# Hybrid trunk: scores woven between transposes and copied by ScalarE, part 2's sums beside the norm, six refills

## The edit

1. The eight score products stand in the loop over the eight transpose groups: group j (from 2 on) is followed by score j - 2; scores 6 and 7 come after the loop. Two steps are woven behind each group and behind each of the two last scores (before: one behind each group, two or one behind each score). The wait for all sixteen silus moves up, behind the second group. The scores use ScalarE's banks, and ScalarE stores them by a plain copy, without the triangle; above the diagonal the head's exponential is 0.
2. REFILL has six heads, 5, 9, 13, 17, 21 and 26, so head 26 leaves units 40, 41 and 42 ready.
3. Part 2's sums for layers 1 to 3 leave the down projection and stand in the first norm of their layer, behind the sum of squares; VectorE reads them after its part of the norm.

```diff
--- before.py
+++ after.py
@@ -41,7 +41,7 @@
 NADA = 24
 EARLY = 4
 WOVEN = 4
-REFILL = (5, 12, 19, 26)
+REFILL = (5, 9, 13, 17, 21, 26)
 BEFORE_SUMS = max(EARLY + 1, WOVEN + 2)
 FIRST_UNITS = 3
 MIXER_REDUCED = {8: 2, 10: 3, 13: 4}
@@ -290,7 +290,7 @@
 
         def ffn_reduced(l):
 
-            return list(zip((2, 4, 6, 8, 11, 16), ffn_parts(l)))
+            return [(k, part) for k, part in zip((2, 4, 6, 8, 11, 16), ffn_parts(l)) if part[1] != 2]
 
         def load_ffn(l):
             pending = [(pl, 4 * m + k) for pl, m in ffn_parts(l) for k in range(4)]
@@ -618,6 +618,8 @@
                     if j < 3:
                         return
                     close_bank("act", last)
+                    if l and which == 0:
+                        reduce_part(l, 2)
                     norms[0] += 1
                     count["which"] = which
                     if (l, which) == (1, 0):
@@ -677,6 +679,12 @@
                     place["step"] += steps
                 weave(12)
                 pe.wait_ge(xbc_silu, 16 * o + 8)
+
+                def score(g):
+
+                    b = open_bank("act")
+                    mm(b[:, 0:256], xbcT[:, 16 + g, 0:P], xbcT[:, 24 + g, :])
+                    close_bank("act", mm(b[:, 256:384], xbcT[:, 16 + g, P:S], xbcT[:, 24 + g, P:S]))
                 for j in range(8):
                     b = open_bank("dve")
                     for tt in range(TT):
@@ -685,16 +693,15 @@
                     close_bank("dve", last)
                     if j == 1:
                         running_sums(dtv[:, 4], M_H, 1 if o == 0 else 3)
+                        pe.wait_ge(xbc_silu, 16 * o + 16)
+                    if j >= 2:
+                        score(j - 2)
                     if j == 5:
                         rows_at = sum_rows(m_pieces, 1 + o * 2)
-                    weave(1)
-                note(("score", o))
-                pe.wait_ge(xbc_silu, 16 * o + 16)
-                for g in range(M_G):
-                    b = open_bank("dve")
-                    mm(b[:, 0:256], xbcT[:, 16 + g, 0:P], xbcT[:, 24 + g, :])
-                    close_bank("dve", mm(b[:, 256:384], xbcT[:, 16 + g, P:S], xbcT[:, 24 + g, P:S]))
-                    weave(2 if g < 4 else 1)
+                    weave(2)
+                for g in (6, 7):
+                    score(g)
+                    weave(2)
                 note(("head", o))
                 for h in range(M_H + 4):
                     if h < M_H:
@@ -1382,9 +1389,6 @@
                         stream(f0 + 36)
                     if j == 7:
                         stream(f0 + 37)
-                for g in range(M_G):
-                    b = take()
-                    give(V.tensor_tensor(scT[:, g, :], b[:, 0:384], upto[:, :], ALU.mult))
                 a0 = mark[("head", o)][0]
 
                 def pair_out(p):
@@ -1644,6 +1648,8 @@
             reduced_part(0, 1)
             for l in range(DEPTH):
                 norm(l, 0)
+                if l:
+                    reduced_part(l, 2)
                 if l % 3 == 0:
                     mamba(l // 3)
                 elif l % 3 == 1:
@@ -1809,6 +1815,9 @@
                 silu(15)
                 log_exp_table()
 
+                for g in range(M_G):
+                    b = take()
+                    give(A(scT[:, g, :], b[:, 0:384], ACT.Copy))
                 for h in range(M_H):
                     b = take()
                     if h == 0:
```

## What the kernel has to compute

```python
for i in range(DEPTH):                       # DEPTH = 4
    mod = (cond @ ada_w[i] + ada_b[i])       # six parts of 1024: sh1, sc1, gt1, sh2, sc2, gt2
    h = rms_norm(x, norm1_w[i]) * (1 + sc1) + sh1
    y = mamba2 (i = 0, 3), rwkv7 (i = 1) or fox (i = 2) of h
    x = x + (1 + gt1) * y
    h = rms_norm(x, norm2_w[i]) * (1 + sc2) + sh2
    x = x + (1 + gt2) * ((silu(h @ w1) * (h @ w3)) @ w2)
```

## The kernel as it stood

| | us |
|---|---|
| median of 3 runs | 1894.96 (1892.52 to 1897.79) |
| profiled execution, its own time | 1888.21 |
| its span | 1886.2 |
| TensorE busy | 1741.3 (92%) |
| VectorE busy | 1308.3 (69%) |
| ScalarE busy | 860.5 (46%) |
| mean granted TensorE clock | 0.969 |

### Profiler output for the unedited kernel

One profiled execution on the slowest core, in us unless ns is written; L12 is line 12 of the kernel. 1 busy time (PEld: TensorE's weight loads), 2 busy tenths in 40 slices (PEclk: granted clock), 3 DMA queues, 4 the chain that ended last, 5 costly groups with the idle time before them and its releaser, 6 DMA issues.

```text
span 1886.2 us, 37923 instructions
## 1 busy us (share of the span) xinstructions
PE 1741.3 (92%) x16237; PEld 1641.6 (87%) x16237; DVE 1308.3 (69%) x1880; ACT 860.5 (46%) x1195; POOL 21.6 (1%) x62
## 2 busy tenths in 40 slices
PE   4998889999969987879999899899999999999999
PEld 3997688999948867569999888799998998889998
DVE  7897885899462757437995444689966986767553
ACT  3663653444231232224443553454434747745542
POOL 4000000000000000000000000000000000000000
PEclk9998989999989999989999999999999999999999
DMA  9562454999604300038997342279973641448551
GB/s 324 161 198 89 170 212 157 330 352 351 208 1 156 126 26 5 3 120 305 345 343 252 110 135 68 90 261 345 345 281 105 186 135 46 144 147 290 180 200 68
DMA packets 217799, 347.40 MB, mean 184 GB/s; under 512 B 8416, under 2 KB 175024, under 8 KB 217632
## 3 DMA queue, kind: packets, MB, share of 16 engines
q1 hardware_dynamic: 215856, 344.22, 53.9%
q10 hardware_dynamic: 1648, 0.43, 0.1%
q0 software_dynamic: 128, 0.33, 0.1%
HBM read 343.91 MB, written 1.05 MB: 183 GB/s over the span
## 4 chain that ended last, share of the span: by engine, by line
PE 85%; DVE 7%; ACT 4%; issue 3%; DMA 1%; POOL 0%; ACTq 0%; DVEq 0%; POOLq 0%
PE psum_dve L435 33%; PE psum_act L435 27%; PE psum_acc L435 24%; DVE arena L1191 1%; DVE w_lo L1220 1%; DMA ring<-in_m_in_w_dram 1%; PE psum_act L438 1%; DMA ring<-in_ada_w_dram 1%; DVE arena L1373 0%; DVE arena L1357 0%; DVE arena L1497 0%; DVE x L1313 0%; ACT w_hi L1708 0%; DVE hT L1291 0%; PE psum_dve L438 0%
## 5 line engine op out<-in xcount | busy, mean ns | idle before, releaser
L1220 DVE TENSOR_TENSOR w_lo<-ring,w_hi 128x1024 fp32r<-128x1024 f32 x424 | 509.3, 1221 | 212.1 <-ACT w_hi L1708 209.0
L1708 ACT ACTIVATE w_hi<-ring 128x1024 fp32r<-128x1024 f32 x424 | 449.7, 1061 | 438.3 <-DMA ring<-in_ffn_w_dram 223.4
L435 PE MATMUL psum_dve<-h_lo,w_hi 128*128 128x256 f32 x1216 | 341.9, 281 | 0.0
L435 PE MATMUL psum_act<-h_lo,w_hi 128*128 128x256 f32 x960 | 274.9, 286 | 0.0
L1191 DVE SCALAR_TENSOR_TENSOR arena<-ring,vcol,arena 128x512 f32<-128x512 f32 x336 | 238.8, 747 | 3.7
L435 PEld LDWEIGHTS psum_dve<-h_lo,w_hi 128*128 128x128 f32 x1216 | 230.2, 189 | 0.0
L435 PE MATMUL psum_act<-h_hi_ffn,w_hi 128*128 128x256 f32 x704 | 200.7, 285 | 19.4 <-DVE w_lo L1220 11.1
L435 PE MATMUL psum_act<-h_hi_ffn,w_lo 128*128 128x256 f32 x704 | 200.2, 284 | 0.0
L435 PE MATMUL psum_acc<-g_hi,w_hi 128*128 128x256 f32 x704 | 199.5, 283 | 0.0
L435 PE MATMUL psum_dve<-h_hi_ffn,w_hi 128*128 128x256 f32 x704 | 197.3, 280 | 0.0
L435 PE MATMUL psum_acc<-g_lo,w_hi 128*128 128x256 f32 x704 | 197.3, 280 | 0.0
(11 more groups left out here) (305 smaller groups left out, 3432.7 us busy)
## 6 DMA issues: line engine op xcount, KB each, us to landing
ring<-in_ffn_w_dram SPq DMA_DIRECT2D x132, 1024.0 KB, 6.8
ring<-in_ada_w_dram SPq DMA_DIRECT2D x96, 1024.0 KB, 7.0
ring<-in_m_in_w_dram SPq DMA_DIRECT2D x48, 1024.0 KB, 5.4
ring<-in_m_out_w_dram SPq DMA_DIRECT2D x16, 1024.0 KB, 4.9
ring<-in_r_w_rkv_dram SPq DMA_DIRECT2D x12, 1024.0 KB, 5.1
ring<-in_f_qkvf_w_dram SPq DMA_DIRECT2D x12, 1024.0 KB, 5.3
ring<-in_r_out_w_dram SPq DMA_DIRECT2D x4, 1024.0 KB, 4.8
ring<-in_f_out_w_dram SPq DMA_DIRECT2D x4, 1024.0 KB, 4.9
```

What stands on the lines that cost most here:

```text
L435: return nc.tensor.matmul(o, l, r, start=start, stop=stop, skip_group_check=True)
L1220: tell(V.tensor_tensor(o, raw, hi, ALU.subtract), split_ready, hold=False)
L1708: tell(A(o, raw, ACT.Copy), hi_ready)
```

## A guess before measuring

TensorE holds 85% of the chain of waits. Terms -4.2 - 6.5 - 6.7 - 4.5 + 1.3 - 5.1 = -25.7 us take the profiled 1888.21 to 1862.5, against the median 1869 us; own range 1864 to 1875, chance 0.55.

## Measured

The kernel now needs 1.5% less time.

| | before | after |
|---|---|---|
| median of 4 runs each, us | 1896.19 (1892.52 to 1897.79) | 1866.64 (1864.64 to 1870.46) |
| profiled execution, its own time | 1888.21 | 1868.16 |
| its span | 1886.2 | 1866.4 |
| mean granted TensorE clock | 0.969 | 0.972 |

The ratio is 0.9849 with a 95% interval of 0.9826 to 0.9873: 29.6 us less between the medians (25.7 were forecast), and 1866.6 us where 1869 was forecast.

A forecast was written before the change was run, and what follows sets the result against it.

The forecast's parts named there:

- layer 3, transposes to heads: Scores between transposes, copied by ScalarE, remove TensorE's waits there; heads start at 1552.42 instead of 1556.61, 4.2 us less.
- layer 0, transposes to heads: Same removal of waits, half clock left as before: 6.9 us less, 6.5 after a new 0.4 us wait.
- layer 0, heads, with head 0's wait: Three refills with a part instead of two: 1.3 us more; head 0's woven step waits 0.4 us for its unit.
- layer 3, heads: Refills there carry no part; a split of 1.22 us alone was taken to hold nothing up, cost nothing.
- layer 3, four gate units: Six refills remove the 3.30 us idle behind the heads and the half clock after it: 6.7 us less.
- layer 0, heads' end to the second sum: Split wait of 3.27 us goes, unit 43's split and the transfer behind it come earlier: 4.5 us less.
- three feed-forward parts: Part 2's sums, 1.70 us each, leave three down projections and hide in the norms' gap: 5.1 us less.
- the period: TensorE's round between transposes: four transposes 0.35, one score 0.57, two woven steps 0.80, together 1.72 us.
- The third rival: Transposes hold the clock at half in both layers' stretches to the heads: 5.3 us slower, 1900 us; chance 0.03.
- The first rival: Wait behind the heads is only passed on; the refills' 11.2 us are not had: 1880 us; chance 0.20.
- The second rival: Norms keep their clock because the gap shrinks from 2.76 to 1.1 us: 5.9 us more gained, 1863; chance 0.15.
- the 6.75 us that the prediction added: Whole kernel: profiled execution lies 6.75 us below the shown runs' median 1894.96, so 1862.5 became a forecast of 1869 us.

The follow-up runs named there:

- e4: The kernel after, unchanged, run once more beside the experiments on it; ratio to the kernel before 0.9864 (0.9842 to 0.9886), 25.7 us less.
- e8: Kernel after, but all eight scores behind the transposes, still ScalarE's copies, two steps per group, one per second score; ratio to the kernel before 0.9873.
- e1: Kernel before with only the scores between transposes, two woven steps and ScalarE's copies; four refills and part 2's sums unchanged; ratio 0.9941, 11.2 us less.
- e7: Kernel after with layer 1's parts 3 and 4 also summed in its first norm, last refill at head 25; ratio to the kernel before 0.9866.
- e9: Kernel after with a seventh refill at head 29, so unit 43 is ready behind the heads; ratio to the kernel before 0.9863.
- e3: Kernel before with only part 2's sums moved into the norms of layers 1 to 3; ratio 0.9977 (0.9959 to 0.9995), 4.3 us less.
- e1 to e3: Kernel before with one of the three edits alone each: scores and copies 0.9941, six refills 0.9949, part 2's sums 0.9977; product 0.9868.
- e5: Kernel after, but scores between the transposes keep VectorE's banks and its triangle product; ratio to the kernel before 0.9933 (0.9911 to 0.9955).

## Afterwards

### Why the prediction was right

By its own steps, first profile of each kernel, us:

| step | forecast | measured |
|---|---|---|
| layer 3, transposes to heads | -4.2 | -3.65 |
| layer 0, transposes to heads | -6.9 | -6.1 (e4: -9.3) |
| layer 0, heads, with head 0's wait | +1.3 + 0.4 | +1.9 |
| layer 3, heads | 0 | +0.8 |
| layer 3, four gate units | -6.7 | -6.6 |
| layer 0, heads' end to the second sum | -4.5 | -4.8 |
| three feed-forward parts | -5.1 | -6.6 |
| layer 1's mixer | 0 | +5.3 |

*Transposes to heads.* The mechanism held: no idle over 1.1 us, and none behind the running sums. The size fell short by 0.6 us in layer 3 because the period is 1.8 us and not 1.72. ScalarE's timeline of the kernel after shows it from copy to copy; the two rows below it are the conversions of which the earlier trace rows speaks.

```profile
155.31 0.49 ACT L1820 ACTIVATE arena<-psum_act 128x384 f32<-128x384 f32 x1 [1.31 <-PE psum_act L435]
157.12 0.49 ACT L1820 ACTIVATE arena<-psum_act 128x384 f32<-128x384 f32 x1 [1.32 <-PE psum_act L435]
...
217.18 2.16 ACT L1714 ACTIVATE w_hi<-ring 128x1024 fp32r<-128x1024 f32 x2
...
225.04 1.06 ACT L1714 ACTIVATE w_hi<-ring 128x1024 fp32r<-128x1024 f32 x1 [3.31 <-DMA ring<-in_m_in_w_dram]
```

The copies wait 1.3 us of every 1.81 for TensorE, so it is TensorE that sets the pace; the 0.09 us per period are the turn from a transpose to a score, which I had no price for and left out. The copies were free, as put. In layer 0 the half clock was forecast as it was before, and it came in the first profile (0.85) but not in e4; the forecast of 6.9 lies between 6.1 and 9.3, and which of the two a run gets is luck. The step that carried the gain is the second one between the transposes with the copies on ScalarE, rather than the scores there (e8).

*The third rival* needed both stretches at half clock. Layer 3's was granted 1.00 throughout, and in e4 so was layer 0's, with eight groups of transposes in each; it is refuted. The Trainium skill ("TensorE: Matmul & The Clock Gate", Part 4: PE-mode transpose) has it that a transpose "doesn't count as PE-busy the same way". These rows don't contradict that for transposes by themselves, since two steps, and mostly a score, stand between any two groups; here it had no consequence.

*Heads.* The three refills with a part show in pairs of waits of 0.5 to 0.8 us (183.48 above and its follower at 185.88 among them), 3.0 us in all without the last one, which e1 has too; two waits of 1.24 and 1.30 stood there before. With head 0's 0.58 that makes 1.1 of the 1.9 us. The other 0.8 comes up in layer 3 as well, whose refills were put at nothing, and there it can be placed. TensorE's windows in the kernel after, layer 3: heads 9 and 10, then heads 11 and 12, behind the refill of head 9.

```profile
1552.00:1554.62 2.62, 2.62 (x24) 1.00 0.92 295
1554.62:1557.49 2.87, 2.87 (x24) 1.00 0.25 89
```

Two heads take 2.62 us, but 2.87 where a refill stands at an odd head two heads earlier: 0.25 us more, spread so finely that no idle time is listed. In layer 3 of the kernel before this is so for heads 5 and 19 and not for 12 and 26; in the kernel after for 5, 9, 13, 17 and 21 and not for 26. Three more make 0.8 us. The other eleven traces show the same, e7 with its refill at head 25 once more. So the prediction misread the rows where it said that a split at heads 5 and 19 held nothing up: no idle time was shown, but 0.25 us went each time. What TensorE waits for there is not shown. Layer 0 has one such refill more than before (5, 9 and 17 for 5 and 19); the rest of its 0.8 us is not placed. Refills at even heads alone were not run.

*Behind the heads, layer 3.* The wait and the half clock went together, as put (6.6 us for 6.7). The first rival, that the wait is handed on, fell there.

*Behind the heads, layer 0.* Right for its reason in the kernel after: the end is set by the transfer. SP's queue after, answering to the earlier trace rows:

```profile
219.59 0.37 SPq L2130 DMA_DIRECT2D ring<-in_m_in_w_dram  x1
```

Counted from the heads' end (215.17 before, 211.98 after), the issue moved from 11.5 to 7.6 us and the use from 17.8 to 13.1; the prediction, made on the time axis of before, had 7.4 and 13.7. The conversion of unit 43 came 5.2 us behind the heads' end, and 5.1 was put. The transfer took 5.45 us rather than 6.3, the "somewhat less load" of the prediction. In e9, where SP issues this load at 206.52 and so before the heads' end, the silu's wait is gone: it was the late issue that the wait came from. What the earlier split costs VectorE at the heads' end takes the gain back.

*Part 2's sums.* 1.70 us each was the right price; e3 alone gave 4.3 (0.9 to 7.7 by its interval), and the feed-forward parts show 1.6, 2.9 and 2.1 in the first profiles and 1.7, 1.9 and 1.5 over all traces. Of the 6.6 in the table 1.5 are scatter. The second rival, that the norms keep their clock, is refuted: with the gap at 1.08 and 1.09 us the 6.6 us behind it were granted 0.57 and 0.74 (0.74 and 0.55 before; e3 0.58 and 0.74). In layers 2 and 3 of all traces it is 0.57 to 0.79 with the sums in the gap and 0.55 to 0.77 without.

*The sum.* -25.7 forecast, e1 to e3 multiply to 25 us, e4 gave 25.7. That the first comparison gave 29.6 is inside its interval (24.1 to 33.0 us of 1896.19), and the median came out 2.4 us under the forecast. The number that misled was the median of before. It came from three runs, later four (1896.19); the 67 runs of the same kernel beside the experiments have medians of 1889.05 to 1890.26, some 1 to 2 us above the profiled 1888.21. By these numbers the 6.75 us that the prediction added are mostly the scatter of those few runs, and so are the 4 us by which the first comparison exceeds e4. That the terms add up so closely is luck in part: the heads cost 1.0 us more than put and the two stretches to the heads gave 1.4 less, against 1.5 us of scatter in the feed-forward parts.

### What to carry to other kernels

When an in-order engine waits for another one at the seam of two phases, look for independent work to interleave there, and at the same time for a third engine that can take the small copies: here the copies alone gave 3 us and the order alone nothing by the ratios, both together 11. Of the interleaved work the second woven step gave most and the scores some 2 us (e8). What stands behind the last dependent product in a queue counts as much as the product itself; in e5 a split that had to stand behind the last score made head 0's wait grow from 0.58 to 3.64 us. And a wait that is moved into a gap is free only as long as it asks for nothing that the gap's own work holds: one and two groups of sums in layer 1's norm left its mixer's first product at 12.40 us behind the root, and with a third it came 3.5 us later.

### What the runs showed of the hardware that I had not expected

The granted clock is not a function of the program. The same waits of 1.10 and 1.06 us at the same places of layer 0 were followed by a mean of 0.85 over 22.4 us in one execution and of 1.00 over 19.1 us in another; layer 1's mixer scatters over 8 us (307.7 to 315.8), of which the granted clock is only a part. So one profiled execution against another can mislead by 5 to 8 us in a kernel of 1866, and single terms have to be read stretch by stretch, from equal clocks.

Sixteen one-column matmuls in a gap made no difference to the clock that the traces can tell: with them and 1.09 us idle, the next 6.6 us were granted 0.57 or 0.74 in the kernel after; with 2.76 us idle and no such matmuls, 0.74 or 0.55 in the kernel before.

A cost can hide where no idle time is listed: a refill without a part at an odd head took 0.25 us of TensorE's time, in each of 13 traces, while its window shows TensorE busy throughout. It is read from the distance between starts, not from the idle times.
